# A two-layer decoder trunk: rounding of the first feed-forward tiles, normed activations in PSUM, and the order of weight remainders at a segment's entry

**Trace summary.** How to read it: one execution, slowest core, us unless ns; L and a number is a source line. 1 busy time by engine, 2 the same in 40 slices (tenths; PEclk the granted TensorE clock), 3 DMA queues, 4 the chain that set the end, 5 groups by cost and what they waited for, 6 DMA issues and landing times.

```text
span 1233.7 us, 19075 instructions
## 1 busy us (share of the span) xinstructions
PE 1202.4 (97%) x7142; PEld 1043.7 (85%) x7142; DVE 783.1 (63%) x1121; ACT 511.9 (41%) x1040; POOL 883.5 (72%) x885
## 2 busy tenths in 40 slices
PE   9999999999799999999999999999979999999998
PEld 7888877787698899889988777778769889988997
DVE  7954444637882598239645888884688239932971
ACT  6523456633350255125341666655245015511530
POOL 7997433568886898689676444436789689958965
PEclk9999999999899999999999999999999999999999
DMA  7344211123133222323243222222222323332232
GB/s 278 95 126 143 65 52 51 52 86 94 51 114 110 86 103 103 112 84 113 84 139 90 81 70 69 68 72 67 85 69 103 103 70 120 118 103 69 104 111 94
DMA packets 35098, 117.45 MB, mean 95 GB/s; under 512 B 4417, under 2 KB 4930, under 8 KB 34886
## 3 DMA queue, kind: packets, MB, share of 16 engines
q1 hardware_dynamic: 33416, 112.83, 28.5%
q10 hardware_dynamic: 1598, 3.51, 1.2%
HBM read 111.07 MB, written 2.11 MB: 92 GB/s over the span
## 4 chain that ended last, share of the span: by engine, by line
PE 91%; DVE 7%; issue 1%; ACT 1%; DMA 0%; POOL 0%; ACTq 0%; SPq 0%; DVEq 0%; POOLq 0%
PE PS L1839 61%; PE PS L2175 27%; DVE w_lo L1605 2%; DVE hn_b L1586 1%; DVE hn_a L1586 1%; DVE tc_lo L1599 1%; PE PS L2270 1%; DVE Al L1581 0%; DVE tmp L1577 0%; DVE Al L1480 0%; PE PS L2085 0%; PE PS L2298 0%; DMA w_raw<-in_wt_dram 0%; ACT w_hi L1028 0%; DVE nmB L1743 0%
## 5 line engine op out<-in xcount | busy, mean ns | idle before, releaser
L712 POOL TENSOR_TENSOR w_lo<-w_raw,w_hi 128x256 fp32r<-128x256 f32 (+1 forms) x512 | 395.4, 803 | 11.0
L707 POOL TENSOR_SCALAR w_hi<-w_raw 128x1024 fp32r<-128x1024 f32 (+2 forms) x132 | 140.9, 1067 | 305.0 <-PE PS L1839 279.0
L2175 PE MATMUL PS<-tc_hi,w_hi 128*128 128x256 f32 x1008 | 286.4, 284 | 21.3 <-DVE w_lo L1605 12.5
L2175 PE MATMUL PS<-tc_hi,w_lo 128*128 128x256 f32 x1008 | 286.0, 284 | 0.0
L2175 PE MATMUL PS<-tc_lo,w_hi 128*128 128x256 f32 x1008 | 286.0, 284 | 0.0
L2175 PEld LDWEIGHTS PS<-tc_hi,w_hi 128*128 128x128 f32 x1008 | 192.2, 191 | 23.0 <-DVE w_lo L1605 22.8
L1839 PE MATMUL PS<-Hh,w_hi 128*128 128x512 f32 x496 | 204.7, 413 | 4.4 <-DVE tmp L1572 4.4
L1839 PE MATMUL PS<-Ah,w_hi 128*128 128x512 f32 (+1 forms) x544 | 207.7, 382 | 0.0
L1839 PE MATMUL PS<-Ah,w_lo 128*128 128x512 f32 (+1 forms) x544 | 205.1, 377 | 0.0
L1839 PE MATMUL PS<-Al,w_hi 128*128 128x512 f32 (+1 forms) x544 | 205.0, 377 | 0.0
L1839 PE MATMUL PS<-Hl,w_hi 128*128 128x512 f32 x496 | 194.7, 392 | 0.2 <-DVE Hl L1260 0.2
(11 more groups left out here) (298 smaller groups left out, 1892.1 us busy)
## 6 DMA issues: line engine op xcount, KB each, us to landing
w_raw<-in_wt_dram SPq DMA_DIRECT2D x181, 512.0 KB, 3.6
w_raw<-in_wt_dram SPq DMA_DIRECT2D x16, 384.0 KB, 3.1
w_raw<-in_wt_dram SPq DMA_DIRECT2D x8, 448.0 KB, 3.5
QKR<-QKP ACTq DMA_DIRECT2D x24, 128.0 KB, 4.7
xT<-in_x_t_dram SPq DMA_DIRECT2D x8, 256.0 KB, 5.3
out_dram<-xT SPq DMA_DIRECT2D x8, 256.0 KB, 2.0
mT<-in_mem_t_dram SPq DMA_DIRECT2D x1, 1024.0 KB, 9.7
cn<-in_constants_dram SPq DMA_DIRECT2D x1, 594.5 KB, 7.2
```

Source lines behind the costliest of these rows:

```text
L707: nc.gpsimd.tensor_scalar(w_hi[:, sl, 0:nk], w_raw[:, raw, 0:nk], 0.0, 1.0, ALU.add, ALU.mult).then_inc(w_round, 1)
L712: lo = nc.gpsimd.tensor_tensor(w_lo[:, sl, w], w_raw[:, raw, w], w_hi[:, sl, w].bitcast(F32), ALU.subtract)
L2175: last = nc.tensor.matmul(out_, w[:, b + k], a[:, q, k], start=q < 4 and k == 0 and j == 0, stop=k == 3 and j == 2, skip_group_check=q > 3)
```

**Starting point.**

| what | value |
|---|---|
| median of three runs | 1238.78 us |
| the profiled execution's own time, and its span | 1235.45 us, 1233.7 us |
| TensorE matmul busy (PE) | 1202.4 us, 97% |
| VectorE (DVE), ScalarE (ACT), GpSimd (POOL) busy | 783.1, 511.9, 883.5 us |
| mean of a rounding by ScalarE, L1028, from `w_raw` | 623 ns |
| mean of a remainder by VectorE, L1605, from `w_raw`; shortest seen at 332.49 us | 1108 ns; 810 ns |
| normed activations, L1586, four of them from 298.05 us | 4.64 us |
| fourth sum of the first pair of layer 0, L680: start, duration | 327.88 us, 1.27 us |
| first product of that pair, L2175: start | 333.35 us |
| granted TensorE clock, 327 to 334 us and 334 to 338 us | 0.84 and 0.50 |
| granted TensorE clock, 338 to 342 us and 424 to 430 us | 0.93 and 1.00 |

**Task.**

```python
for i in range(DEPTH):                       # DEPTH = 2
    h = rmsnorm(x, norm1[i])
    ...                                      # mixer and cross-attention give mix, xo
    x = x + concat([mix, xo]) @ w_out[i]
    h = rmsnorm(x, norm2[i])                 # x: 512 tokens x 1024
    gu = h @ w_gate_up[i]                    # 1024 x (2 * 2816)
    x = x + (silu(gu[..., :2816]) * gu[..., 2816:]) @ w_down[i]
```

**Modification.** Three things are edited. (1) `w_hi` of the plain gate/up tiles 2 to 7 of a layer is written by ScalarE (`tile_hi`) and no longer by GpSimd's `tensor_scalar`; GpSimd still makes `w_lo`. (2) ScalarE copies `rinv` to a PSUM bank, the normed activations read it there, and their first four blocks' second halves are written to PSUM, from which the token sums read. (3) In the first pair of a segment the remainders are made in the order 4, 5, 6, 0, 3 (`V_LO_FIRST`) and rounded in the order 4, 5, 6, 0, 1, 2, 3 (`HI_FIRST`); at the entry of a later segment VectorE makes one of them behind each of the last five residual additions, where before it made one behind the seventh addition and four behind the eighth. Counts of semaphores follow from that.

```diff
 V_LO = [0, 3, 4, 5, 6]
+V_LO_FIRST = [4, 5, 6, 0, 3]
 P_LO = [1, 2]
+HI_FIRST = [4, 5, 6, 0, 1, 2, 3]
+ACT_TILES = 2 * NS - 2
...
+def starts_segment(p):
+
+    return p % NSP in (0, SEG[0][1] - NS, SEG[0][1] - NS + SEG[1][1])
+
+
+def low_count(p, q):
+
+    return len(V_LO) * p + (V_LO_FIRST if starts_segment(p) else V_LO).index(q) + 1
...
+def act_rounds(n):
+
+    return any(T_FFN[l] + 2 <= n < T_FFN[l] + 2 * NS for l in range(2))
...
-        T_SRC = [hn_a[:, :, 0:HALF_T], quarters(4, 6), quarters(2, 4), hn_a[:, :, HALF_T:SEQ], hn_b[:, :, 0:HALF_T],
-                 hn_b[:, :, HALF_T:SEQ], quarters(6, 8)]
+        T_SRC = [hn_a[:, :, 0:HALF_T], quarters(6, 8), quarters(2, 4), quarters(4, 6), hn_b[:, :, 0:HALF_T],
+                 hn_b[:, :, HALF_T:SEQ], hn_a[:, :, HALF_T:SEQ]]
         T_ORDER = [0, 4, 5, 3, 2, 1, 6]
         T_WAIT = [4, 8, 8, 10, 11, 12, 12]
+        ROUND_ORDER = [("w", 2), ("w", 3), ("t", 0), ("w", 4), ("t", 1), ("t", 2), ("w", 5), ("t", 3), ("t", 4),
+                       ("t", 5), ("t", 6), ("w", 6), ("w", 7)]
         U_SUM, W_JOIN, UP, C12, P1_COPY = (tmp[0][:, 0:HALF_T], tmp[0][:, HALF_T:SEQ], tmp[1][:, 0:SEQ],
                                            tmp[2][:, 0:HALF_T], tmp[2][:, HALF_T:SEQ])
...
@@ -704,9 +733,13 @@
                     pool.wait_ge(out_open, n - T_OUT[1] - 1)
                 elif n >= SPLIT:
                     pool.wait_ge(dense_done, used_for(n))
-                nc.gpsimd.tensor_scalar(w_hi[:, sl, 0:nk], w_raw[:, raw, 0:nk], 0.0, 1.0, ALU.add,
-                                        ALU.mult).then_inc(w_round, 1)
-                pool.wait_ge(w_round, PLAIN[n] + 3)
+                if act_rounds(n):
+                    l = int(n >= T_FFN[1])
+                    pool.wait_ge(s_round, tile_round(l, n))
+                else:
+                    nc.gpsimd.tensor_scalar(w_hi[:, sl, 0:nk], w_raw[:, raw, 0:nk], 0.0, 1.0, ALU.add,
+                                            ALU.mult).then_inc(w_round, 1)
+                    pool.wait_ge(w_round, POOL_ROUNDS[n] + 3)
                 for i in range(0, nk, 2):
                     w = slice(i, min(i + 2, nk))
...
@@ -1017,14 +1050,22 @@
                     if q in (0, 6):
                         m = n + (q == 6)
                         act.wait_ge(w_in[m % RAW], (m // RAW + (m % RAW > 0)) * 16)
-                    elif q != 4:
+                    elif q == 4:
+                        act.wait_ge(w_in[n % RAW], (n // RAW + (n % RAW > 0)) * 16)
+                    else:
                         act.wait_ge(s_add, 4 * p + {1: 2, 2: 1, 3: 3, 5: 4}[q])
                     if i > plain_pairs(s) and q == 6:
                         act.wait_ge(dense_done, n)
                     elif i > plain_pairs(s):
                         act.wait_ge(product, 6 * (p - 1) + q + 1)
-                    elif q in (0, 2):
+                    elif q < 4:
                         act.wait_ge(dense_done, n - 1 + q // 2)
+                    elif q == 6 and s:
+                        act.wait_ge(dense_done, seg_base(l, s - 1) + 2 * SEG[s - 1][1])
+                    elif s:
+                        act.wait_ge(product, 6 * (p - 1) + q + 1)
+                    else:
+                        act.wait_ge(dense_done, n - 2 * NS)
                     nc.scalar.activation(wq_hi[:, b:b + 4], pair_source(n, q), ACT.Copy).then_inc(s_round, 1)
...
+                def tile_hi(j):
+
+                    n = T_FFN[l] + j
+                    act.wait_ge(w_in[n % RAW], (n // RAW + (n % RAW > 0)) * 16)
+                    act.wait_ge(dense_done, n - 1)
+                    nc.scalar.activation(w_hi[:, slot_of(n)], w_raw[:, n % RAW], ACT.Copy).then_inc(s_round, 1)
+
+                tile_hi(2)
+                act.wait_ge(dense_free, seg_base(l, 0) + 1)
+                nc.scalar.activation(PS[:, SS_BANK], rinv[:], ACT.Copy).then_inc(std_done, 1)
+                tile_hi(3)
                 gate_silu(0)
                 hidden_hi(0)
                 tokens_hi(0)
+                tile_hi(4)
                 gate_silu(1)
+                tokens_hi(1)
+                tokens_hi(2)
+                tile_hi(5)
                 hidden_hi(1)
-                for j in range(1, 7):
-                    tokens_hi(j)
-                for i in range(2, NS):
-                    gate_silu(i)
-                    hidden_hi(i)
+                tokens_hi(3)
+                tokens_hi(4)
+                tokens_hi(5)
+                tokens_hi(6)
+                tile_hi(6)
+                gate_silu(2)
+                tile_hi(7)
+                hidden_hi(2)
+                gate_silu(3)
+                for q in HI_FIRST[:3]:
+                    weight_hi(0, NS, q)
+                hidden_hi(3)
...
-                    for q in range(7):
+                    for q in HI_FIRST[3 * (s == 0):]:
                         weight_hi(s, plain_pairs(s), q)
...
-                def both_out(i):
-                    for j in range(2):
-                        n = seg_base(l, 0) + 2 * i + j
-                        dve.wait_ge(dense_done, n + 1)
-                        nc.vector.tensor_tensor(t512[1 + j], PS[:, bank_of(n)], rinv[:], ALU.mult).then_inc(dense_free, 1)
+                def tile_out(j):
+                    n = seg_base(l, 0) + j
+                    dve.wait_ge(dense_done, n + 1)
+                    nc.vector.tensor_tensor(t512[1 + j % 2], PS[:, bank_of(n)], rinv[:], ALU.mult).then_inc(dense_free, 1)
...
                 def normed(k0, k1):
 
+                    dve.wait_ge(std_done, 3 * l + 3)
                     for k in range(k0, k1):
-                        nc.vector.scalar_tensor_tensor((hn_a, hn_b)[k // 4][:, k % 4], xT[:, k], col(R_N2 + 8 * l + k), rinv[:],
+                        dst = (hn_a, hn_b)[k // 4][:, k % 4]
+                        if k < 4:
+                            nc.vector.scalar_tensor_tensor(PS[:, 2 + k // 2, k % 2 * HALF_T:(k % 2 + 1) * HALF_T], xT[:, k, HALF_T:SEQ],
+                                                           col(R_N2 + 8 * l + k), rinv[:, HALF_T:SEQ], ALU.mult, ALU.mult)
+                            dst = dst[:, 0:HALF_T]
+                        w = dst.shape[1]
+                        nc.vector.scalar_tensor_tensor(dst, xT[:, k, 0:w], col(R_N2 + 8 * l + k), PS[:, SS_BANK, 0:w],
                                                        ALU.mult, ALU.mult).then_inc(joined, 1)
 
                 def tokens_sum(j):
 
-                    dst, a, b, need = ((T_SRC[2], T_SRC[3], T_SRC[0], 8), (T_SRC[3], T_SRC[5], T_SRC[3], 9),
-                                       (T_SRC[1], T_SRC[5], T_SRC[2], 9), (T_SRC[6], T_SRC[4], T_SRC[1], 11))[j]
+                    q, a, b, op, need = ((3, T_SRC[5], T_SRC[2], ALU.subtract, 8), (1, T_SRC[3], T_SRC[0], ALU.add, 9),
+                                         (2, T_SRC[2], T_SRC[0], ALU.subtract, 9), (6, T_SRC[4], T_SRC[1], ALU.subtract, 10))[j]
                     dve.wait_ge(joined, tokens_of(l, need))
-                    nc.vector.tensor_tensor(dst, a, b, ALU.subtract).then_inc(joined, 1)
...
-                    low(0)
+                    if i > plain_pairs(s):
...
                     nc.vector.tensor_tensor(UP[:, HALF_T:SEQ], part(3), W_JOIN, ALU.add).then_inc(joined, 1)
+                    if i == plain_pairs(s):
+                        low(0)
                     low(3, 4)
...
-                both_out(0)
-                normed(0, 2)
+                tile_out(0)
+                tile_out(1)
+                normed(0, 4)
                 gated(0)
-                normed(2, 4)
+                normed(4, 6)
                 hidden_lo(0)
-                normed(4, 8)
-                both_out(1)
+                tile_out(2)
+                normed(6, 8)
                 tokens_sum(0)
+                tokens_sum(1)
+                tile_out(3)
+                tokens_sum(2)
                 gated(1)
-                tokens_sum(1)
+                tokens_sum(3)
                 hidden_lo(1)
-                tokens_sum(2)
-                tokens_sum(3)
                 tokens_lo(0)
-                both_out(2)
+                tile_out(4)
                 tokens_lo(1)
+                tokens_lo(2)
+                tokens_lo(3)
+                tile_out(5)
+                tokens_lo(4)
                 gated(2)
-                tokens_lo(2)
+                tokens_lo(5)
+                tile_out(6)
                 hidden_lo(2)
-                tokens_lo(3)
-                both_out(3)
-                tokens_lo(4)
+                tokens_lo(6)
+                for q in V_LO_FIRST[:3]:
+                    weight_low(0, NS, q)
+                tile_out(7)
                 gated(3)
-                tokens_lo(5)
+                weight_low(0, NS, V_LO_FIRST[3])
                 hidden_lo(3)
-                tokens_lo(6)
-                for q in V_LO:
-                    weight_low(0, NS, q)
+                weight_low(0, NS, V_LO_FIRST[4])
```

(39 more changed lines are left out.)

**Effect.** Slower: a run takes 1.2% more time than it did.

The changed kernel takes 1253.02 us (median of four runs, 1252.59 to 1254.35) where the kernel before, measured beside it, takes 1238.62 us (1236.62 to 1241.5). The ratio is 1.0116 with a 95% interval of 1.0095 to 1.0138: 14.4 us slower.

The account below looks back on a forecast made before the run. TensorE was taken to bound the kernel except for waits at feed-forward and later segment entries. 1238.8 + 25 (four later entries, +6.3 us each) - 4 (two feed-forward entries) gave near 1259 us, range 1249 to 1267.

Parts of the forecast that it names:

- The hold of the bank: At each later segment entry, remainder 5 delays the addition freeing down tile 7's PSUM bank; tile 7 starts 6.1 us late.
- The slow clock after it: At each later segment entry, some 5 us at the 1.2 GHz level follow the wait, costing about 2.4 us.
- TensorE's old wait at these entries: At the four later segment entries, the new order removes the wait for a join: 2.2 us each, 8.7 us in all.
- The feed-forward entries: At the two feed-forward entries, pairs start near 331.5 instead of 333.35, as the sums end near 325: -4 us together.
- The mechanism for the faster side: At later entries, sums come early enough that VectorE never holds the bank: 1224 us; faster by over 0.3% given 0.08.

**Why the prediction was right, and where it was off.**

The forecast was 1259 us with a range of 1249 to 1267, slower at 0.88; the kernel takes 1253.02 us, 14.4 us more than before. The direction, the cause and the size of the loss hold; the gain elsewhere was set too low, and the time lies near the lower end of the range. The terms 1238.8 + 25 - 4 add up to 1259.8, and 418.0 and the three durations behind it to 420.2, 0.1 us later than written; neither changes anything.

*The main cause.* VectorE runs its instructions in program order, and the new order puts a weight remainder (that of product 5, made from the last of GpSimd's four sums of weight blocks) ahead of the residual addition that frees the PSUM bank of the last down tile. At each of the four later segment entries VectorE stood idle for 14.0 to 14.6 us, the last 10 us of them with that addition ready, and TensorE waited 5.7 to 5.8 us for it. With the segment entries' part of the change alone in the kernel before, the kernel took 1261.57 us against 1236.46 us, 25.1 us slower. With the whole change, but remainder 5 behind that one addition, it took 1236.1 us. With remainder 0 (which the first product needs) ahead of remainder 5 as well, on VectorE and on ScalarE, it took 1220.28 us against 1237.28 us. So the loss was order alone, neither the engines' amount of work nor where the data lay.

*The hold of the bank (the last down tile waits for the addition behind the late remainder), forecast at 6.1 us an entry.* It was 5.8 us. The forecast took the end of the fourth sum from the trace before and added a rounding (0.6), a remainder (0.9) and an addition (0.7), 2.2 us; measured were 0.6, 0.6 and 0.7, and 2.1 us from the end of the sum to the tile. The sums also ended a little earlier after tile 5 than before (9.0 us after GpSimd started on tile 7's split, not 9.5), as VectorE was idle beside them.

*The slow clock after it, forecast at 2.4 us.* The last down tile took 7.1 to 8.1 us instead of 5.4, so the slow clock cost 1.6 to 2.6 us; its first 3.3 to 4 us ran at a granted clock of 0.50 to 0.57.

*TensorE's old wait at these entries, for VectorE's join of two products, given back, forecast at 2.2 us an entry.* It is gone from the waits. The three together were forecast at 6.3 us an entry and 25 us in all; the four stretches came out at 5.8, 6.3, 6.3 and 6.6 us, 25.0 us.

*The feed-forward entries, forecast at -4 us: the mis-sized term.* The two traces have them at -5.9 and -2.8 us, -8.7 together; in three other kernels with the same entry they are 7.2, 7.2 and 9.0 us shorter. This part alone made the kernel 5.8 us faster (3.3 to 8.2; the medians differ by 4.3), as in its trace 3.6 us of the 7.2 were lost again to the slow clock at two later entries. The forecast was right that the entry would hang on the fourth sum and not on VectorE's amount of work, but it put the end of that sum at 325 and the work behind it at 6.4 us. Counted from the start of the layer's out-projection, which was 0.8 us later in this trace, the sum ended at 323.3, and 5.3 us lay between it and the first product. The remainders, the output and the gate took 0.6 to 0.7 us each; GpSimd was idle from the end of the sum to 329.14. Part of the gain lies in the clock as well. TensorE's wait of 2.2 us in the middle of the plain tiles is gone, and with it the slow matmuls that followed it in layer 0 (granted clock 0.63 from 303.4 to 307.4 us).

*The sum of the parts.* The loss alone is 19.4 to 28.2 us, the gain alone 3.3 to 8.2 us, and the whole 11.8 to 17.1 us by their intervals; they agree, but no closer than that. Behind the feed-forward entry's change alone the join's waits stay, with the slow clock that sometimes follows them; in the whole change those waits are gone.

*The mechanism for the faster side*, that the sums come early enough for VectorE never to hold the bank, did not come about: the sums begin only after the last down tile's split, and the fourth ended at 412.6 us, where the addition could have run from 403.5. The forecast priced a kernel without the hold, with half of the feed-forward entries' waits gone, at 1224 us. Putting the additions and remainder 0 ahead removes the same hold from the other end, and took 1220.28 us.

The Trainium skill, page "Perfetto Trace Analysis", section "Identifying the Most-Contended Engine", says to take the engine with the highest occupancy and optimize that one first, with the busy share of the weight loads among the measures of TensorE's headroom. That is TensorE in both kernels (97% busy, weight loads 85 and 84%). VectorE's and GpSimd's busy times fell (by 26 and 30 us) and the time rose. The Trainium skill says on the same page, section "Optimization Strategy", to look for the gaps of that engine and for the instruction that will update the semaphore it waits on; here that leads straight to the residual addition, which VectorE ran some 10 us after its tile was done.

**What to carry to other kernels.**

Before moving an instruction forward on an in-order engine, ask when its last operand comes, and look at what then stands behind it: anything that frees a buffer or a bank for the bottleneck engine goes ahead of it. Sort by when operands arrive and by when results are needed, not by what fits into a gap. When a change has a gaining and a losing part, time each part by itself: here the loss of 25.1 us hid a gain of 4 to 6 us, and one other order turned the whole into 17 us less than before.

**What the runs showed of the hardware.**

The same wait is not always followed by the same clock. In one execution of the kernel before, TensorE waited 2.22 us at 303.44 in the plain tiles of layer 0, and the granted clock was 0.63 over the next 4 us; at the same place of layer 1 it waited 2.13 us at 895.34, and the clock stayed at 1.00. The 96 matmuls behind the wait took 23.66 and 22.11 us.

The same shows between kernels. In the kernel before, TensorE waited 2.15 us for the join at the last segment entry and then went on at 2.4 GHz (granted clock 1.00), with matmuls 0.12 us apart:

```profile
1144.88 0.36 PE L2175 MATMUL PS<-tc_hi,w_hi 128*128 128x256 f32 x1 [2.15 <-DVE tmp L1627]
...
1145.32 0.28 PE L2175 MATMUL PS<-tc_hi,w_hi 128*128 128x256 f32 x1
1145.43 0.28 PE L2175 MATMUL PS<-tc_lo,w_hi 128*128 128x256 f32 x1
```

With the feed-forward entry's change alone, at the same place after 2.17 us, it went on at the 1.2 GHz level (granted clock 0.66 from 1138 to 1143 us, which takes in the wait and the rise), 0.21 us apart, and the stretch took 2.1 us more:

```profile
1139.02 0.39 PE L2253 MATMUL PS<-tc_hi,w_hi 128*128 128x256 f32 x1 [2.17 <-DVE tmp L1697]
...
1139.63 0.41 PE L2253 MATMUL PS<-tc_hi,w_hi 128*128 128x256 f32 x1
1139.85 0.41 PE L2253 MATMUL PS<-tc_lo,w_hi 128*128 128x256 f32 x1
```

The ten runs of that kernel spread over 6.5 us, and their times go with the mean granted clock: the four fastest (1228.5 to 1230.2 us) had 0.993 to 0.994, the three slowest (1233.8 to 1235.1 us) 0.989. The four runs of the kernel with remainder 0 and the additions ahead, which has no such wait at its later entries, all had 0.994 and spread over 2.2 us. So a wait of 2.2 us cost its own length here, and sometimes almost as much again.

A remainder by VectorE (128x512, both inputs in SBUF) took from 0.68 to 1.79 us in the kernel after. In the rows looked at, the ones of 0.7 us lie where GpSimd was idle. The Trainium skill, page "SBUF — State Buffer", section "SBUF: two separate sides", says that VectorE instructions with two SBUF inputs and GpSimd instructions that read SBUF exclude each other for a whole instruction. The traces agree in kind: 0.69 us at 324.74, when GpSimd had ended its sums, and 1.77 us at 322.82, when it was making the last of them.
